# The merge of recurrence and attention: attention's matrix as one weight unit, and two weight units split inside the recurrence

### What does this kernel compute?

```python
def rwkv7_mix(p_r, p_k, p_v, p_wd, p_ad, p_gd, ...):      # y = 512 tokens x 1024
    ...
    y = rwkv7_scan(r, decay, k, v, -kk, kk * a)            # state recurrence, 16 heads of 64
    ...                                                    # mean, var of each head
    yn = ((y - mean) * lax.rsqrt(var + GN_EPS)).reshape(B, S, RWKV_DIM) * gn_w + gn_b
    return (yn + bonus) * g

def second_block(x, mem, ...):
    ...
    y_rwkv = rwkv7_mix(...)                                # 512 x 1024
    y_attn = dilated_mixture(hd(q), hd(k), hd(v))          # 512 x 256
    merged = (jax.nn.sigmoid(gate_r) * (y_rwkv @ p_rwkv[l].astype(f32))     # 1024 x 1024
              + jax.nn.sigmoid(gate_a) * (y_attn @ p_attn[l].astype(f32)))  # 256 x 1024
    h = h + (merged @ w_out[l].astype(f32)).astype(h.dtype)                 # 1024 x 1024
    h = h + memory_cross_attention(rmsnorm(h, norm_x_g[l]), ...)
    u = rmsnorm(h, norm_ffn_g[l]) @ ffn_w1[l]
    h = h + (jnp.square(jax.nn.relu(u)) @ ffn_w2[l]).astype(h.dtype)
    return rmsnorm(h, norm_final_g)

def reference(x, ...):
    x = first_block(x, ...)                                # four layers: mixer and MLP
    return second_block(x, mem_2, ...)
```

### What does the change do?

Attention's matrix p_attn (256 x 1024, 1 MB) becomes one unit: one DMA, laid out over a whole slot, with a stage `mattn` of four groups of its own. `merge` keeps the four units of p_rwkv. The unit of p_attn is split in chunk 1 of the recurrence and the first unit of p_rwkv in chunk 5: the high part on ScalarE, after the first two copies of `cZ` of that chunk, and the low part on GpSimd, by `pool_split`. The split at the last group of g2 is left out. VectorE makes the lower parts of the recurrence's output two tiles at a time after the groups of `mattn`, the last four after its last group. The merged tiles are split within the groups of `merge` into tiles of their own, `oh` and `ol`, from which out2 reads; they lie where gates and, later, the reloaded `kx` lie, and the reload of `kx` and `vx` is issued after out2. The diff, cut to its core:

```diff
-        return self.i * self.st.upg + (self.st.u0 + self.c * self.st.upg + s)
+        return self.i * self.st.upg + self.first() + s
+    def first(self):
+        return self.st.u0 + (0 if self.st.one_unit else self.c * self.st.upg)
     def slot(self, s):
-        return (self.st.u0 + self.c * self.st.upg + s) % 2
+        return (self.first() + s) % 2
...
-        return self.half_i * self.st.upg + (self.st.u0 + self.c * self.st.upg + s) // 2
+        return self.half_i * self.st.upg + (self.first() + s) // 2
...
     rl = at("rl", 48, [P, ND, T], F32R)
+    oh = at("oh", 0, [P, ND, T], F32R)
+    ol = at("ol", 16, [P, ND, T], F32R)
     mg = at("mg", 0, [P, ND, T], base_at=XH_AT)
...
     tiles_split("ysplit", ND)
-    stage("merge", None, 8, 1, None, lin(0), rhs="y", kind="merge")
+    stage("mattn", a["p_attn_2"][0], 4, 1, 2, lin(0), rhs="a", kind="mattn")
+    stage("merge", a["p_rwkv_2"][0], 4, 1, 8, lin(0), rhs="r", kind="merge")
     tiles_split("msplit", ND)
-    stage("out2", a["w_out_2"][0], 4, 1, 8, lin(0), rhs="y", kind="fin").gain = G_X
+    stage("out2", a["w_out_2"][0], 4, 1, 8, lin(0), rhs="o", kind="fin").gain = G_X
     stage("wq", a["xa_wq_2"][0], 4, 1, 8, lin(0), kind="scale", hook=True)
...
-        if st.kind == "merge":
-            return (a["p_attn_2"][0], 0, 2, j * 256) if j < 4 else (a["p_rwkv_2"][0], 0, 8, (j - 4) * 256)
         return st.w, st.row0 + su * st.kb, st.kb, st.col(j)
-    srcs = {"x": (xh, xl), "h": (hh, hl), "y": (yh, yl), "m": (mh, ml), "g": (gdh, gdl)}
-    unit_rows = [8 if st.kind != "merge" and st.kb is None else st.kb if st.kb else (2 if c < 4 else 8)
-                 for st in order for c in range(st.groups) for _ in range(st.upg)]
+    srcs = {"x": (xh, xl), "h": (hh, hl), "y": (yh, yl), "m": (mh, ml), "g": (gdh, gdl), "a": (yah, yal), "r": (rh, rl), "o": (oh, ol)}
+    unit_rows = [8 if st.kb is None or st.one_unit else st.kb for st in order for _ in range(1 if st.one_unit else st.groups * st.upg)]
...
+    def whole(buf, slot):
+        return buf[:, slot].rearrange("p k n -> p (k n)").rearrange("p (k n) -> p k n", k=2)
...
         def body(p, first):
+            if st.one_unit:
+                if p.c == 0:
+                    sp.wait_ge(lower, p.unit(0) + 1)
+                    sp.dma_start(whole(raw, p.slot(0)), st.w.rearrange("(k p) n -> p k n", p=P)).then_inc(landed[p.slot(0)], 16)
+                return
             for su in range(st.upg):
...
     def split_next(fn, eng, p, st):
+        if st.one_unit or st.name == "g2" and p.c == 3:
+            return
         if st.name == "lora" and p.c == 1:
...
                 slot = p.slot(su)
-                kb = st.kb if st.kind != "merge" else (2, 8)[p.c // 4]
+                kb = st.kb
                 pe.wait_ge(lower, p.unit(su) + 3)
...
                     at_ = slice(0, P)
-                    if st.kind == "merge" and p.c < 4:
-                        ops = (yah, yal)
-                        if p.c == 0:
-                            pe.wait_ge(s("side_split"), k + 3)
-                    elif st.kind == "merge":
-                        ops = (rh, rl)
+                    if st.kind == "mattn" and p.c == 0:
+                        pe.wait_ge(s("side_split"), k + 3)
                     if st.kind == "g2":
...
                         at_ = slice(96 * k, P)
-                    if need and (p.c < 1 or st.kind == "merge" and p.c == 4) and not (st.kind == "merge" and p.c < 4):
+                    if need and p.c < 1:
                         pe.wait_ge(split, need(kk))
...
                         for n_, (wt, oi) in enumerate(terms):
-                            last = nc.tensor.matmul(banks[mt][:, 0:st.n], wt[at_, slot, k, mt * P:mt * P + P],
+                            stat_ = wt[at_, slot, k, mt * P:mt * P + P] if not st.one_unit else \
+                                whole(wt, slot)[:, k, p.c * 256 + mt * P:p.c * 256 + mt * P + P]
+                            last = nc.tensor.matmul(banks[mt][:, 0:st.n], stat_,
                                                     ops[oi][at_, kk, 0:st.n],
...
                                                     stop=k == kb - 1 and su == st.upg - 1 and n_ == 2)
-                last.then_inc(units, 1)
+                if st.one_unit and p.c < 3:
+                    last.then_inc(s("attn_merged"), 1)
+                else:
+                    last.then_inc(units, 1)
             if first and st.kind == "vtok":
...
                 early(p)
-            dve.wait_ge(units, p.unit(st.upg - 1) + 3)
+            if st.one_unit and p.c < 3:
+                dve.wait_ge(s("attn_merged"), p.c + 1)
+            else:
+                dve.wait_ge(units, p.unit(st.upg - 1) + 3)
             b = 2 * p.pair()
...
+    EARLY_SPLIT = {1: At(stages["mattn"], 0, 0, 0), 5: At(stages["merge"], 0, 0, 0)}
     def act_chunks(act):
...
                 act_z(act, c, g, 0)
+            if c in EARLY_SPLIT:
+                act_split(act, EARLY_SPLIT[c], 0)
             for l in range(1, 6):
...
             tok = VT[:, c]
+            if c in EARLY_SPLIT:
+                pool_split(pool, EARLY_SPLIT[c])
             pool.wait_ge(s("hd_scaled"), c + 1)
...
         pool.dma_start(x[:], x_spill).then_inc(s("x_back"), 16)
-        pool.wait_ge(s("msplit_y"), ND)
+    def pool_kv_back(pool):
+        pool.wait_ge(units, stages["out2"].u0 + 6)
         pool.dma_start(kx[:], kv_spill[:, 0:8]).then_inc(s("kv_back"), 16)
...
-    def dve_merge(p, b):
+    def dve_mattn(p, b):
         dve = nc.vector
-        if p.j == 0:
+        if p.c == 0:
             dve.wait_ge(s("gates_back_attn"), 64)
-        if p.j == 4:
-            dve.wait_ge(s("gates_back_rwkv"), 64)
         for mt in range(2):
-            t = p.j * 2 + mt
-            if p.j < 4:
-                dve.tensor_tensor(mg[:, t], ps[b + mt][:], gl[:, t], ALU.mult).then_inc(evac, 1)
-            else:
-                dve.tensor_tensor(gl[:, t], ps[b + mt][:], gl[:, t], ALU.mult).then_inc(evac, 1)
-                dve.wait_ge(evac, p.group() * 2 + 5 + mt)
-                dve.tensor_tensor(mg[:, t - ND], mg[:, t - ND], gl[:, t], ALU.add).then_inc(s("msplit_y"), 1)
-        if p.j == 3:
-            dve_rwkv_lower(dve, range(2, ND))
+            t = p.c * 2 + mt
+            dve.tensor_tensor(mg[:, t], ps[b + mt][:], gl[:, t], ALU.mult).then_inc(evac, 1)
+        dve_rwkv_lower(dve, ((), (0, 1), (2, 3), (4, 5, 6, 7))[p.c])
+        if p.c == 3:
+            dve.wait_ge(lower, stages["merge"].u0 + 3)
...
-    def dve_before_merge(p):
-        if p.j == 3:
-            dve_rwkv_lower(nc.vector, range(2))
-    def act_merge(p):
-        ts = {2: (0, 1), 3: range(2, ND)}.get(p.j, ())
-        for t in ts:
+    def act_mattn(p):
+        for t in range(ND) if p.c == 0 else ():
             nc.scalar.wait_ge(s("ysplit_y"), NC)
...
-    def act_msplit(act):
-        act.wait_ge(units, stages["merge"].u0 + 10)
-        for t in range(ND):
-            act_upper(act, "msplit", t, mg[:, t])
-    def dve_msplit(dve):
-        dve.wait_ge(s("x_back"), 16)
-        for t in range(ND):
-            dve_lower_y(dve, "msplit", t, mg[:, t])
+    def dve_merge(p, b):
+        dve = nc.vector
+        if p.c == 0:
+            dve.wait_ge(s("gates_back_rwkv"), 64)
+        for mt in range(2):
+            t = p.c * 2 + mt
+            dve.tensor_tensor(gl[:, ND + t], ps[b + mt][:], gl[:, ND + t], ALU.mult).then_inc(evac, 1)
+        for mt in range(2):
+            t = p.c * 2 + mt
+            dve.wait_ge(evac, p.group() * 2 + 5 + mt)
+            dve.tensor_tensor(mg[:, t], mg[:, t], gl[:, ND + t], ALU.add).then_inc(s("msplit_y"), 1)
+        for mt in range(2):
+            t = p.c * 2 + mt
+            dve.wait_ge(acted, stages["msplit"][1] + t + 3)
+            dve.tensor_tensor(ol[:, t], mg[:, t], oh[:, t], ALU.subtract).then_inc(split, 1)
+        if p.c == 3:
+            dve.wait_ge(s("x_back"), 16)
+    def act_merge(p):
+        for mt in range(2):
+            act_upper(nc.scalar, "msplit", 2 * p.c + mt, mg[:, 2 * p.c + mt], to=oh)
...
         pool_stage(pool, G["out2"])
+        pool_kv_back(pool)
         pool_stage(pool, G["xo"])
...
         pe_chunks(pe)
+        pe_stage(pe, G["mattn"])
         pe_stage(pe, G["merge"])
...
         act_chunks(act)
+        act_stage(act, G["mattn"], custom=act_mattn)
         act_stage(act, G["merge"], custom=act_merge)
-        act_msplit(act)
         act_stage(act, G["out2"])
...
         dve_chunks(dve)
-        dve_stage(dve, G["merge"], custom=dve_merge, early=dve_before_merge)
-        dve_msplit(dve)
+        dve_stage(dve, G["mattn"], custom=dve_mattn)
+        dve_stage(dve, G["merge"], custom=dve_merge)
         dve_stage(dve, G["out2"])
```

(7 more changed lines are left out.)

### What does the profiler show before the change?

The page is one execution under the profiler, slowest core; times in us unless marked ns, Lnnn a source line. Parts: engine busy times, 40 slices in busy tenths (PEclk is TensorE's granted clock), DMA queues, the critical chain, the costliest instruction groups (busy, mean ns, idle before and its releaser), DMA issues. The chain is left out here.

```text
span 3497.9 us, 51578 instructions
## 1 busy us (share of the span) xinstructions
PE 3381.7 (97%) x21476; PEld 2766.8 (79%) x21476; DVE 1753.9 (50%) x1938; ACT 1185.9 (34%) x1477; POOL 485.9 (14%) x435
## 2 busy tenths in 40 slices
PE   7999999999999999999999999999998888999998
PEld 6588888888888888887588888887777776878887
DVE  7665243364345554345665253655686444555242
ACT  3632122432222232222632124234664442332122
POOL 2111011021011021011111012000141120111011
PEclk9999999999999999999999999999999998999999
DMA  4233333223232233233233323333322114313322
GB/s 131 63 101 96 96 96 108 83 87 106 88 104 84 97 100 105 91 102 104 68 97 96 102 92 107 114 125 115 102 89 65 40 49 137 105 60 96 96 96 73
DMA packets 314085, 329.54 MB, mean 94 GB/s; under 512 B 22834, under 2 KB 305461, under 8 KB 313397
## 3 DMA queue, kind: packets, MB, share of 16 engines
q1 hardware_dynamic: 307141, 303.39, 27.2%
q0 software_dynamic: 4464, 19.40, 1.7%
q10 hardware_dynamic: 2304, 4.20, 0.3%
HBM read 312.28 MB, written 14.68 MB: 93 GB/s over the span
## 5 line engine op out<-in xcount | busy, mean ns | idle before, releaser
L488 PE MATMUL ps<-xh,wh 128*128 128x512 f32 x2360 | 930.5, 394 | 10.1 <-DVE wl L425 10.1
L488 PE MATMUL ps<-xh,wl 128*128 128x512 f32 x2360 | 919.9, 390 | 0.0
L488 PE MATMUL ps<-xl,wh 128*128 128x512 f32 x2360 | 919.7, 390 | 0.0
L425 DVE TENSOR_TENSOR wl<-raw,wh 128x2048 fp32r<-128x2048 f32 (+2 forms) x286 | 639.9, 2237 | 425.5 <-ACT wh L420 424.8
L420 ACT ACTIVATE wh<-raw 128x2048 fp32r<-128x2048 f32 (+2 forms) x287 | 527.5, 1838 | 712.3 <-PE ps L488 677.0
L488 PEld LDWEIGHTS ps<-xh,wh 128*128 128x128 f32 x2360 | 444.0, 188 | 114.9 <-issue 23.6
L488 PEld LDWEIGHTS ps<-xl,wh 128*128 128x128 f32 x2360 | 444.1, 188 | 95.5 <-issue 4.3
L488 PEld LDWEIGHTS ps<-xh,wl 128*128 128x128 f32 x2360 | 443.7, 188 | 93.1
L488 PE MATMUL ps<-hh,wh 128*128 128x512 f32 x1280 | 498.5, 389 | 1.2 <-DVE wl L425 1.2
L488 PE MATMUL ps<-hl,wh 128*128 128x512 f32 x1280 | 498.0, 389 | 0.0
L488 PE MATMUL ps<-hh,wl 128*128 128x512 f32 x1280 | 498.0, 389 | 0.0
(11 more groups left out here) (420 smaller groups left out, 3590.1 us busy)
## 6 DMA issues: line engine op xcount, KB each, us to landing
raw<-in_mlp_w SPq DMA_DIRECT2D x128, 1024.0 KB, 5.3
raw<-in_ffn_w SPq DMA_DIRECT2D x32, 1024.0 KB, 5.3
raw<-in_w_in SPq DMA_DIRECT2D x31, 1024.0 KB, 5.4
raw<-in_a_w_in SPq DMA_DIRECT2D x20, 1024.0 KB, 5.0
raw<-in_c_w_in SPq DMA_DIRECT2D x12, 1024.0 KB, 5.1
raw<-in_a_w_out SPq DMA_DIRECT2D x16, 640.0 KB, 4.1
raw<-in_b_w_in SPq DMA_DIRECT2D x8, 1024.0 KB, 5.3
raw<-in_xa_wkv SPq DMA_DIRECT2D x8, 1024.0 KB, 6.1
```

The source lines that it names most:

```text
L425: nc.vector.tensor_tensor(wl[:, p.slot(su), 0:n], raw[:, p.slot(su), 0:n], wh[:, p.slot(su), 0:n], ALU.subtract).then_inc(lower, 1)
L488: last = nc.tensor.matmul(banks[mt][:, 0:st.n], wt[at_, slot, k, mt * P:mt * P + P], ops[oi][at_, kk, 0:st.n], start=k == 0 and su == 0 an ...
```

### How fast was the old version?

| | us |
|---|---|
| time, median of 3 runs | 3504.57 (3503.52 to 3508.16) |
| the profiled execution, its own time | 3499.66 |
| its span in the trace | 3497.9 |
| TensorE busy (PE) | 3381.7 (97%) |
| VectorE busy (DVE) | 1753.9 (50%) |
| ScalarE busy (ACT) | 1185.9 (34%) |
| GpSimd busy (POOL) | 485.9 (14%) |

### What was expected?

TensorE, 97% busy, was taken as the bound, its idle time counting one for one. Waits of 13.3 us plus slow clock of 2.1 and 1.0 us gave 16.4; less 2.8, net 13.6 us: 3491.0 us, range 3485.5 to 3497.5.

### Faster or slower?

The kernel needs nearly the same time, 0.41% less.

| | before | after |
|---|---|---|
| time, median (lowest to highest) | 3505.6 us (3500.74 to 3515.34), 6 runs | 3490.05 us (3488.67 to 3492.31), 6 runs |
| the profiled execution | 3499.66 us | 3490.07 us |
| its span | 3497.9 us | 3488.3 us |

The ratio is 0.9959, with a 95% interval from 0.9949 to 0.9969: 14.4 us faster, 10.9 to 17.9 us. The kernel before scatters over 15 us, its longer runs at a lower mean granted clock (of 27 further runs of it, those at 0.985 or less took 3508.09 to 3515.26 us, those at 0.989 or more 3498.45 to 3502.51 us), and its profiled execution, at 0.989, was one of its quicker ones, so the two spans differ by only 9.6 us.

A forecast was written before the change was run, and what follows sets the result against it.

The forecast's parts named there:

- The first wait: After the attention half, TensorE's 9.8 us wait vanishes once p_rwkv's first unit is loaded and split inside the recurrence.
- The second wait: At the start of out2, TensorE's 3.5 us wait vanishes because the merged tiles' lower parts are made group by group.
- The slow clock: After the two waits around the merge, TensorE regains full pace: 2.1 us behind the first, 1.0 us behind the second.
- The price in the recurrence: In chunks 1 and 5, two 1.92 us ScalarE splits, partly hidden, cost 1.4 us each, 2.8 us together.
- GpSimd's splits: In the recurrence, GpSimd's two splits should fall into slack; no cost was charged.
- The later reload of the keys: The memory keys' later reload, for the cross attention, should fall into slack; no cost was charged.

### Why was the prediction right, and where its steps were off?

The time was forecast at 3491.0 us (3485.5 to 3497.5), faster, and came to 3490.05 us. The main cause of the gain is what the forecast named: two waits of TensorE around the merge, 9.8 us between the attention half and the recurrence's half and 3.5 us before out2, and the slow clock behind each, are gone. From the last head scaling of the recurrence to the first sum of squares of out2 the kernel took 86.48 us before and 69.28 us after, 17.2 us less, where 16.4 us were forecast. Each wait taken back by itself, as told below, lengthened that stretch again, by 12.7 and by 5.5 us.

**The first wait.** It was put down to VectorE's stream standing behind the late-landing, late-split first unit of p_rwkv. With that unit loaded and split late again in the changed kernel, TensorE stood still for 8.8 us, the stretch grew from 68.15 to 80.80 us, and the kernel took 3498.02 us against 3491.79 us beside it. Right. But the forecast gave load and split one credit. With the load early and the split made on ScalarE and VectorE at the start of the attention half, no wait came back and the stretch took 68.17 us: the load ahead is what counts, and the split, 1.92 and 2.29 us on the two engines in the kernel before, fits there.

**The second wait.** Splitting the merged tiles group by group was to save 3.5 us and 1.0 us of slow clock. With that part alone undone, a wait of 3.3 us and 14 matmuls in the next 5 us came back, the stretch grew by 5.5 us and the time by 6.65 us. Right in kind, a little more in size.

**The slow clock.** In the 5 us after the waits 13 and 18 matmuls ran before the change, at granted clocks of 0.53 and 0.76, between the two levels of 1.2 and 2.4 GHz; after it 24 and 23 ran at 1.00. With either wait taken back the slow clock came back behind it: 12 matmuls at 0.50, the lower level, in the 5 us after the first wait, 14 at 0.66 after the second. Right.

**The price in the recurrence.** This step was off: 2.8 us were charged, for two ScalarE copies alone. Between the first and the last of VectorE's copies into `cX`, which open each of the eight chunks (0 to 7), the recurrence grew by 5.0 us, from 196.5 to 201.5 us, and about half of that is not the splits. With slots free early, two 1 MB loads of p_rwkv now run at the start of the last chunk, chunk 7; TensorE's longest wait there grew from 1.95 to 3.60 us, and the distance between the two head scalings around it from 27.27 to 29.78 us. In the five profiles with a 1 MB load there that distance is 29.56 us or more, in the three without 27.27 us or less. With only those loads put after the recurrence the wait fell to 0.58 us, that distance to 26.20 us and the recurrence to 198.6 us. That kernel took 3483.54 us, 21.6 us under the kernel before on its chip; the changed kernel, on another chip, was 14.2 us under it, and the intervals overlap, so how much time the move gains is not shown. What the splits themselves cost is not shown either. With the split run three more times, in chunks 2, 3 and 4, the stretch around them, from the second to the fifth head scaling, took 90.0 us against 86.7 us, 1.1 us for a split, but in the seven profiles in which nothing there differs it takes from 83.7 to 89.7 us.

**GpSimd's splits.** They were to fall into slack. They do not stay off VectorE: one of its operations, 0.69 us in the kernel before, took 5.57 us while a split ran. The chunk around it (from the fifth head scaling to the sixth), 26.27 us before, took 26.42 us, and 26.27 and 26.98 us in the two kernels without the split in chunk 5, so there the slack did hide it.

**The later reload of the keys.** Right: the reload of `kx` was issued at 3009.7 us and took 5.4 us to land, and its first reader began at 3026.3 us; from the attention half to 130 us after the start of out2 TensorE waited for nothing that the profile lists.

**The sum.** 17.2 us less from the last head scaling to the first sum of squares of out2, 5.0 us more in the recurrence, and 2.6 us later elsewhere ahead of that stretch (1.4 us of it ahead of the first `cX` copy), for which the forecast had no term, make the 9.6 us between the two profiled spans. The medians differ by 15.5 us, as the profile before lies 5.9 us under its median. The agreement within 1 us of the forecast is therefore partly luck: the two profiles alone would have put the gain 4 us lower than the forecast 13.6 us.

### What carries over to other kernels?

Where a stage starts with a wait for a weight unit, ask first when its slot comes free and so when its load starts; an early load alone may close the wait, and the work on it can stay where engines idle. Split operands tile by tile behind the stage that makes them, if the next stage reads them in that order. And ask what an early free slot will trigger: the loads it lets go may land in a stage that they slow.

### What did the runs show of the hardware that was not expected?

**Weight loads beside a stage of many small matmuls.** TensorE's wait called "issue" at the start of chunk 7 was 3.60, 3.87, 3.32 and 4.42 us in the four profiles with two 1 MB loads there, 3.60 us in the one with a single 1 MB load, 1.95 us before the change with two of 256 KB, and 0.85 and 0.58 us with none. The chain before the change has it so:

```profile
2864.78 1.95 issue
```

In the changed kernel the DMA engines were nearly full while it waited (the DMA view of 2866 to 2874 us, queue, packets, MB, share):

```profile
q1 hardware_dynamic: 3319, 2.39, 97.8%
q8 instruction: 1, 0.02, 0.8%
```

The wait also cost some clock, 0.81 (again between the two levels) in the 6 us from 2875 us on; with the loads moved, the 6 us from 2876 us on ran at 1.00. In the changed kernel:

```profile
2875.00:2881.00 6.00, 5.83 (x186) 0.81 0.01 3
2881.00:2889.00 8.00, 7.92 (x288) 1.00 0.02 4
```

That the wait grows with 1 MB loads in flight is shown, though one did as much as two; that it is TensorE's own instructions queueing behind them is only inferred, and no run here shows it. The Trainium skill, "Runtime: NRT & Kernel Launch", section "Instruction fetch mechanics", says that each engine's instructions come in blocks of 16 KiB over a DMA queue and that crossing a block is mostly hidden. The larger of the profile's two instruction queues agrees on the size (136 packets, 2.23 MB, 16.4 KB each; the other has 40 packets and 0.33 MB); hidden it is not here, if the inference holds.

**GpSimd holds VectorE.** VectorE's stream in chunk 5, after the change (start us, us, engine, line):

```profile
2833.59 0.70 DVE L2053 TENSOR_TENSOR hf<-TLB,acc 128x512 f32<-128x512 f32 x1
2834.32 5.57 DVE L2054 TENSOR_TENSOR hf<-hf,i 128x512 f32<-128x512 f32 x1
2839.82 1.28 DVE L2041 TENSOR_TENSOR cTM<-TLB,acc 128x512 f32<-128x512 f32 x2
```

and GpSimd's at that time:

```profile
2834.81 4.53 POOL L754 TENSOR_TENSOR wl<-raw,wh 128x2048 fp32r<-128x2048 f32 x1
```

The VectorE operation reads two tiles of SBUF. It ends 0.55 us after GpSimd's split. The same operation took 0.69 us before the change, and 0.69 us again in the two later kernels in which chunk 5 had no split. Before the change:

```profile
2830.11 0.69 DVE L2031 TENSOR_TENSOR hf<-hf,i 128x512 f32<-128x512 f32 x1
```

With the first unit of p_rwkv loaded late, and so with no split in chunk 5:

```profile
2834.68 0.69 DVE L2057 TENSOR_TENSOR hf<-hf,i 128x512 f32<-128x512 f32 x1
```

The Trainium skill, "SBUF — State Buffer", section "Who interferes with whom", says that a VectorE instruction with two SBUF inputs contends with a GpSimd instruction that reads SBUF, and that the port pair the two engines share is an exclusive lock. The 5.57 us agree with that, though VectorE's record begins 0.49 us before GpSimd's, which no run here explains.
